# Four of the scan's eight channel tiles unsplit in the output projection, as whole fp32 products

## The diff under test

Channel tiles 0 to 3 of the scan's output (`WHOLE = 4`) are no longer split. The scan stage writes them, gated, to `y_whole` in fp32; `ys` keeps the other four. During attention's steps 5 and 6 ScalarE multiplies the four matching raw weight tiles with the norm's gain, in place. `whole_products` multiplies both in fp32, into the PSUM banks where the rest of the scan's sum is added. For the first token tile it runs in attention, half of the columns ahead of the last fold and half behind it; for the second at the start of the output stage. To this end attention's maxima and the output's scan sum share one PSUM tensor. `w_hi` now holds 12 tiles.

```diff
+WHOLE = 4
@@ stage_ssd, ScalarE
-                act.activation(t_hi[:, c, part * 512:(part + 1) * 512], gated[:, n % 2], ACT.Copy).then_inc(hi_done, 1)
+                if part:
+                    act.activation(t_hi[:, c], gated[:], ACT.Copy).then_inc(hi_done, 1)
...
-                act.activation(squares[:, n % 2], gated[:, n % 2], ACT.Square).then_inc(squared, 1)
+                act.activation(squares[:, n % 2], gated_half(n), ACT.Square).then_inc(squared, 1)
@@ stage_ssd, VectorE
-                dve.wait_ge(hi_done, n + 1)
-                dve.tensor_tensor(t_lo[:, c, cut], gated[:, n % 2], t_hi[:, c, cut].bitcast(F32),
-                                  ALU.subtract).then_inc(lo_done, 1)
+                if part:
+                    dve.wait_ge(hi_done, n // 2 + 1)
+                    dve.tensor_tensor(t_lo[:, c], gated[:], t_hi[:, c].bitcast(F32), ALU.subtract).then_inc(lo_done, 1)
@@ new
+def whole_products(pe, ps_ssd, y_whole, w_raw, w_early, n, c):
+    at = n * D_MODEL + c * 512
+    for k in range(KD, KD + WHOLE):
+        pe.matmul(ps_ssd[:, at:at + 512], y_whole[:, n, k - KD], w_raw[:, w_early.index(k), c * 512:(c + 1) * 512],
+                  start=(k == KD), stop=False)
@@ stage_attention, TensorE
+            def first_products(c):
+                pe.wait_ge(w_scaled, WHOLE)
+                pe.wait_ge(chunk_top, N_CH * GROUPS_ALL)
+                whole_products(pe, ps_ssd, y_whole, w_raw, w_early, 0, c)
...
                     if st.fold and u == fold_at(st):
+                        if not st.scores:
+                            first_products(0)
                         fold_group(st)
+                        if not st.scores:
+                            first_products(1)
@@ stage_attention, ScalarE
+                    if st.m in (5, 6) and u in (4, 8):
+                        k = KD + 2 * (st.m - 5) + (u == 8)
+                        act.wait_ge(w_landed[k], 16)
+                        act.activation(w_raw[:, w_early.index(k)], w_raw[:, w_early.index(k)], ACT.Copy,
+                                       scale=keep["cols"][:, ROW_SSDG + k - KD:ROW_SSDG + k - KD + 1]).then_inc(
+                                           w_scaled, 1)
@@ stage_out
-    ssd_tiles, attn_tiles = list(range(KD, K2)), list(range(KD))
+    ssd_tiles, attn_tiles = list(range(KD + WHOLE, K2)), list(range(KD))
...
+            for c in range(2):
+                whole_products(pe, ps_low, y_whole, w_parts[0], w_early, 1, c)
             for n in range(OWN_TILES):
                 for k in ssd_tiles:
                     wait_split(k)
                     for c in range(2):
-                        done = products(n, c, k, ps_ssd[n], KD, K2 - 1)
+                        done = products(n, c, k, ps_ssd[n], None, K2 - 1)
                 done.then_inc(ssd_done, 1)
```

More of the change, by code:

```diff
@@ L1345, in by_head, with stage_ssd @@
     return x.rearrange("p (h d) -> p h d", d=HEAD_DIM)
-def stage_ssd(nc, sem, io, keep, dram, ys, first_loads):
+def stage_ssd(nc, sem, io, keep, dram, ys, y_whole, first_loads):
     f = Factors(keep["own_cols"])
@@ L1386, in stage_ssd @@
         inner, off = sb("inner", [P, 2, WIDTH]), sb("off", [P, 2, WIDTH])
-        squares, gated = sb("squares", [P, 2, 512]), sb("gated", [P, 2, 512])
+        squares, gated = sb("squares", [P, 2, 512]), sb("gated", [P, 512])
         gate_row, gate_bias = sb("gate_row", [1, D_MODEL]), sb("gate_bias", [1, D_MODEL])
@@ L1425, in stage_ssd, with gated_half @@
         halves = [(c, part) for c in (1, 0) for part in range(2)]
+        def gated_half(n):
+            c, part = halves[n]
+            return gated[:] if part else y_whole[:, c].rearrange("p m t -> p (m t)")
+        sb("below_keys", [P, 64])
         early = (sb("early_k", [P, TOK], F32R), sb("early_q", [P, 2, Q_PER_KV, P], F32R),
@@ L1832, in low_part @@
                 c, part = halves[n]
-                cut = slice(part * 512, (part + 1) * 512)
-                dve.wait_ge(hi_done, n + 1)
-                dve.tensor_tensor(t_lo[:, c, cut], gated[:, n % 2], t_hi[:, c, cut].bitcast(F32),
-                                  ALU.subtract).then_inc(lo_done, 1)
+                if part:
+                    dve.wait_ge(hi_done, n // 2 + 1)
+                    dve.tensor_tensor(t_lo[:, c], gated[:], t_hi[:, c].bitcast(F32), ALU.subtract).then_inc(lo_done, 1)
             for n, (c, part) in enumerate(halves):
                 dve.wait_ge(y_turned, n + 1)
-                if n >= 2:
+                if n == 3:
                     dve.wait_ge(squared, n - 1)
-                    dve.wait_ge(lo_done, n - 1)
-                dve.tensor_tensor(gated[:, n % 2].rearrange("p (m t) -> p m t", t=P),
+                    dve.wait_ge(lo_done, 1)
+                dve.tensor_tensor(gated_half(n).rearrange("p (m t) -> p m t", t=P),
                                   ps_b[n % 2][:].rearrange("p (m t) -> p m t", t=P),
@@ L1862, in queries_of, with stage_attention @@
     return dram["q"].rearrange("s (g r) d (n t) -> s n g d r t", r=Q_PER_KV, t=P)
-def stage_attention(nc, sem, io, keep, dram, ya, w_raw, w_early, w_landed, early, first_loads):
+def whole_products(pe, ps_ssd, y_whole, w_raw, w_early, n, c):
[3 more added lines that the diff above has]
+                  start=(k == KD), stop=False)
+def stage_attention(nc, sem, io, keep, dram, ya, y_whole, w_raw, w_early, w_landed, ps_ssd, early, first_loads):
     HEADS_Q = Q_PER_KV * P
@@ L1907, in stage_attention @@
         gated, recip = sb("gated", [P, 2 * P]), sb("recip", [P, 2 * P])
-        ps_max = ctx.enter_context(nc.psum_tensor("at_ps_max", [P, 2 * 1024], F32))
+        ps_max = ps_ssd
         ps_s = ctx.enter_context(nc.psum_tensor("at_ps_s", [P, 2 * HEADS_Q], F32))
@@ L1914, in stage_attention @@
                  "shift_done", "scored", "exp_done", "pv_used", "halves_done", "pool_added", "pool_sum", "dve_added",
-                 "sum_done", "folded", "read_fold", "recip_done", "gated_done", "o32_done", "hi_done", "lo_done")
+                 "sum_done", "folded", "read_fold", "recip_done", "gated_done", "o32_done", "hi_done", "lo_done", "w_scaled")
         (v_landed, ones_row, shift_blank, consts, max_scored, chunk_top, top_done, diag_done, spread_done,
@@ L1918, in stage_attention @@
          exp_done, pv_used, halves_done, pool_added, pool_sum, dve_added, sum_done, folded,
-         read_fold, recip_done, gated_done, o32_done, hi_done, lo_done) = [sem("at_" + x) for x in names]
+         read_fold, recip_done, gated_done, o32_done, hi_done, lo_done, w_scaled) = [sem("at_" + x) for x in names]
         early_k_landed, early_q_landed, q_odd_landed, q_shift_landed = first_loads
@@ L2365, in _, with stage_out @@
             steps(body)
-def stage_out(nc, sem, io, keep, dram, out, ya, ys, w_parts, w_early, w_landed):
+def stage_out(nc, sem, io, keep, dram, out, ya, ys, y_whole, w_parts, w_early, w_landed, ps_low):
     K2, HALF = 2 * WIDTH // P, 512
-    ssd_tiles, attn_tiles = list(range(KD, K2)), list(range(KD))
+    ssd_tiles, attn_tiles = list(range(KD + WHOLE, K2)), list(range(KD))
     order = ssd_tiles + attn_tiles
@@ L2383, in stage_out @@
         w_raw, w_lo = [{k: part[:, w_early.index(k)] for k in order} for part in w_parts]
-        w_hi = sb("w_hi", [P, K2, D_MODEL], F32R)
+        high = sb("w_hi", [P, len(order), D_MODEL], F32R)
+        w_hi = {k: high[:, n] for n, k in enumerate(order)}
         gate, final = sb("gate", [P, D_MODEL]), sb("final", [P, D_MODEL])
@@ L2389, in stage_out @@
         ss, rms, rstd = sb("ss", [P, OWN_TILES]), sb("rms", [P, OWN_TILES]), sb("rstd", [P, OWN_TILES])
-        ps_ssd, ps_attn = [[ctx.enter_context(nc.psum_tensor(f"ou_ps_{a}{n}", [P, 2 * HALF], F32))
-                            for n in range(OWN_TILES)] for a in ("ssd", "attn")]
+        ps_attn = [ctx.enter_context(nc.psum_tensor(f"ou_ps_attn{n}", [P, 2 * HALF], F32)) for n in range(OWN_TILES)]
+        ps_ssd = [ps_low[:, n * D_MODEL:(n + 1) * D_MODEL] for n in range(OWN_TILES)]
         names = ("gate_landed", "final_landed", "hi_done", "low_by_dve", "low_by_pool", "y_rms", "y_rstd", "ssd_done",
@@ L2419, in _ @@
                 pool.wait_ge(hi_done, order.index(k) + 1)
-                pool.tensor_tensor(w_lo[k], w_raw[k], w_hi[:, k].bitcast(F32), ALU.subtract).then_inc(
+                pool.tensor_tensor(w_lo[k], w_raw[k], w_hi[k].bitcast(F32), ALU.subtract).then_inc(
                     low_by_pool, 1)
@@ L2430, in wait_split @@
                 else:
-                    pe.wait_ge(low_by_dve, k - KD + 1 if k >= KD else KD + k // 2 + 1)
+                    pe.wait_ge(low_by_dve, k - KD - WHOLE + 1 if k >= KD else KD - WHOLE + k // 2 + 1)
             def products(n, c, k, bank, first, last):
-                y = (ya if k < KD else ys)[:, n]
-                for p, (a, w) in enumerate(((0, w_hi[:, k]), (0, w_lo[k]), (1, w_hi[:, k]))):
-                    done = pe.matmul(bank[:, c * HALF:(c + 1) * HALF], y[:, a, k % KD],
```

(23 more changed lines are left out.)

## The program it belongs to

```python
def merge_heads(o_attn, g_attn, y_ssd, z, ssd_norm_g, w_out):
    y_a = o_attn * jax.nn.silu(g_attn)
    y_s = rms_norm(y_ssd * jax.nn.silu(z), ssd_norm_g)
    return jnp.concatenate([y_a, y_s], axis=-1) @ w_out

# in hybrid_layer, then in reference
out_l = merge_heads(o_l, ga_l, y_l.reshape(bsz, L, SSD_WIDTH), z_l, ssd_norm_g, w_out)
new_lat = x_lat + g_l * out_l
return rms_norm(x_lat, final_g)
```

## Where the time went without the edit

| | before |
|---|---|
| median of 2 runs | 1010.44 us (1009.46 to 1011.43) |
| profiled execution, its own time | 1011.28 us |
| its span on the slowest core (core 0) | 1009.5 us |
| spans of the 8 cores | 991.5 to 1009.5 us |
| granted TensorE clock, mean of each core | 0.895 to 0.923 |
| busy: TensorE | 867.7 us (86%) |
| busy: VectorE | 635.5 us (63%) |
| busy: ScalarE | 398.3 us (39%) |
| busy: GpSimd | 179.3 us (18%) |

### Its profile

One profiled execution on the slowest core, in us unless ns is written; L12 is line 12 of the kernel. 1 busy time (PEld: TensorE's weight loads), 2 busy tenths in 40 slices (PEclk: granted clock), 3 DMA queues, 4 the chain that ended last, 5 costly groups with the idle time before them and its releaser, 6 DMA issues. The chain is left out here.

```text
span 1009.5 us, 11706 instructions; the slowest of 8 cores (991.5 to 1009.5 us)
## 1 busy us (share of the span) xinstructions
PE 867.7 (86%) x4389; PEld 634.1 (63%) x4389; DVE 635.5 (63%) x802; ACT 398.3 (39%) x732; POOL 179.3 (18%) x157
## 2 busy tenths in 40 slices
PE   4979899958999999999999575867689999999596
PEld 1278799946888888888888553534444433344285
DVE  2468997333864467545664448768766777866683
ACT  3286566231234334433434255500134444455441
POOL 0010111000100000000000000101326566666440
PEclk9877788868999999999999987879579999999799
DMA  8973222141353243423433489570563634000101
GB/s 246 305 230 91 59 58 67 55 104 35 75 142 104 68 126 79 125 75 99 119 86 105 128 272 300 201 220 0 140 131 108 177 107 131 11 11 6 67 18 42
DMA packets 103107, 114.11 MB, mean 113 GB/s; under 512 B 7273, under 2 KB 88073, under 8 KB 100619
## 3 DMA queue, kind: packets, MB, share of 16 engines
q1 hardware_dynamic: 86187, 96.06, 33.8%
q10 hardware_dynamic: 16864, 17.30, 5.0%
HBM read 88.93 MB, written 24.42 MB: 112 GB/s over the span
## 5 line engine op out<-in xcount | busy, mean ns | idle before, releaser
L708 PE MATMUL cm_acc<-h_hi,cm_w_hi 128*128 128x512 f32 (+1 forms) x400 | 151.0, 377 | 9.3 <-DVE first_lo L85 6.9
L709 PE MATMUL cm_acc<-h_lo,cm_w_hi 128*128 128x512 f32 (+1 forms) x400 | 149.2, 373 | 0.0
L2234 ACT ACTIVATE at_prob<-at_ps_s 128x512 f32<-128x512 f32 x144 | 80.6, 596 | 113.2 <-PE at_ps_s L2125 111.8
L2278 DVE TENSOR_REDUCE at_top<-at_ps_max 128x2 f32<-128x1024 f32 (+1 forms) x80 | 85.5, 1113 | 48.8 <-PE at_ps_max L2145 48.3
L1176 DVE SCALAR_TENSOR_TENSOR cm_y<-cm_cells,cols,cm_y 128x2336 f32<-128x2336 f32 x40 | 105.9, 2647 | 0.4
L710 PE MATMUL cm_acc<-h_hi,cm_w_lo 128*128 128x512 f32 (+1 forms) x280 | 103.1, 368 | 0.0
L708 PEld LDWEIGHTS cm_acc<-h_hi,cm_w_hi 128*128 128x128 f32 x400 | 77.1, 193 | 23.4 <-DVE first_lo L85 7.3
L2081 POOL TENSOR_TENSOR at_sum_pool<-at_sum_pool,at_prob 128x1024 f32<-128x1024 f32 x32 | 77.6, 2425 | 69.0 <-ACT at_prob L2234 67.7
L709 PEld LDWEIGHTS cm_acc<-h_lo,cm_w_hi 128*128 128x128 f32 x400 | 77.1, 193 | 12.0
L2172 PE MATMUL at_ps_o<-at_prob,at_v 128*64 128x512 f32 x288 | 81.4, 647 | 0.0
L708 PE MATMUL cm_small<-h_hi,cm_w_hi 128*128 128x256 f32 (+1 forms) x208 | 60.7, 292 | 7.4 <-issue 6.5
(11 more groups left out here) (282 smaller groups left out, 2013.6 us busy)
## 6 DMA issues: line engine op xcount, KB each, us to landing
cm_w_raw<-in_w_in_dram SPq DMA_DIRECT2D x27, 512.0 KB, 5.6
ow_xb<-xb_t SPq DMA_DIRECT2D x10, 1280.0 KB, 7.7
xb_t<-cm_y ACTq DMA_DIRECT2D x10, 1152.0 KB, 4.8
staging<-in_ada_w_dram SPq DMA_DIRECT2D x4, 2048.0 KB, 23.9
x_low<-in_x_t_dram SPq DMA_DIRECT2D x4, 2048.0 KB, 20.6
ou_early_raw<-in_w_out_dram SPq DMA_DIRECT2D x16, 512.0 KB, 7.7
first_w<-in_w_in_dram SPq DMA_DIRECT2D x9, 512.0 KB, 5.2
ow_sums<-cs_rows SPq DMA_DIRECT2D x2, 2048.0 KB, 18.8
```

The source lines that it names most:

```text
L708: pe.matmul(bank, w_hi[:, k], h_hi[:, k, tok:tok + width], start=(k == 0), stop=False)
L709: pe.matmul(bank, w_hi[:, k], h_lo[:, k, tok:tok + width], start=False, stop=False)
L2234: act.activation(pair_of(st.m, u // 2)[:, u % 2], ps_s[:, (u % 2) * HEADS_Q:(u % 2 + 1) * HEADS_Q], ACT.Exp).then_inc(exp_done, 1)
L2278: dve.tensor_reduce(top[:, r:r + 2, x:x + 1], pair, AX.X, ALU.max).then_inc(chunk_top, 1)
```

## Timing with the edit

The kernel now needs 0.92% less time.

| | before | after |
|---|---|---|
| median | 1008.92 us (13 runs) | 999.35 us (14 runs) |
| ratio after/before | | 0.9908, 95% interval 0.9884 to 0.9933 |
| profiled execution, its own time | 1011.28 us | 994.26 us |
| its spans, core by core | 991.5 to 1009.5 us | 983.6 to 992.5 us |
| mean granted TensorE clock of each core | 0.895 to 0.923 | 0.921 to 0.931 |

The ratio is worth 9.3 us (6.8 to 11.7): 1008.92 times 0.0092, 0.0067 and 0.0116. The ratios leave disturbed executions out, the medians do not.

A forecast was written before the change was run, and what follows sets the result against it. It took TensorE's nearly gapless products to set the output stage's end. 10.2 us from that stage, less 2.5 us for scalings, plus 1 us at the scan's end made 8.7 us faster: 1001.5 us, range 997 to 1007.

The forecast's parts named there:

- the price of an fp32 product: Output stage and last fold: an fp32 128x512 product takes 0.475 us, from comparable ones at 3.8 us for eight.
- the four scalings on ScalarE: Inside attention: four weight scalings of about 1.06 us each, charged 2.5 us in all.
- the clock: TensorE's clock around the output stage's start could shift the sum by some 2 us either way.
- the term's 3.8 us: Output stage's start: eight fp32 products take 3.8 us, 2.5 us of it filling the split wait, 1.3 us net.
- not 1.9: Ahead of attention's last fold: four fp32 products take 1.9 us and fit the 4.65 us gap.
- The 48 split products removed: Output stage: 48 of the scan's 96 split products go, at 0.227 to 0.258 us each, 11.5 us on the path.
- The output stage's first product starts 2.50 us earlier: Output stage's start: the opening fp32 products fill 2.5 us of the wait for the first weight tile's split.
- The scan's end: End of the scan stage: it loses two splits, worth an estimated 1 us.
- The prediction's path to no gain: Attention and output stage: scalings stall attention fully and fp32 products run at half clock; the kernel takes 1011.5 us.
- The 3 us it feared: Output stage, in the no-gain path: fp32 products at half the clock cost 3 us more.
- the 8 us: Attention, in the no-gain path: every scaling stalls it by its length and more, through the probability tiles' ring, 8 us.

## Afterwards

### Why the prediction was right, and where it was not

The forecast was 1001.5 us, from a sum of 8.7 us less than 1010.44 us (1001.7 us); measured were 999.35 us and a gain of 9.3 us (6.8 to 11.7). The mechanism held: products moved off the path into TensorE's idle time around attention's last fold. That the sum came out so close is luck, for three of its terms were wrong by 2.5 us or more and cancelled: the price of an fp32 product, the four scalings on ScalarE, and the clock, which had no term.

In what follows the output stage runs from its first instruction to the end, and the drain is the stretch ahead of it, from attention's last exponential. Both are medians of the eight cores. Some executions had stretches at a granted clock of 0.81 in the output stage; what these cost, by the pace of the products in them, is taken off.

**The main cause.** Eight of the sixteen fp32 products run in time in which TensorE would stand idle, around attention's last fold. With the same eight done there, thrown away and done again at the start of the output stage, the output stage takes 55.26 us; with them kept it takes 48.36 us. That is 6.9 us of the gain, and with the eight simply moved to the output stage the kernel took 1.0002 times the time of before. The second cause is the clock: with TensorE's idle time in the kernel before filled by products that nobody uses, its output stage fell from 55.98 to 54.04 us and its drain from 12.90 to 12.04 us, 2.8 us in all. What the change of form does by itself is a small loss. From that filled kernel to the one with fp32 products, filled but not hidden, the output stage grows from 54.04 to 55.26 us, of which 0.94 us lie in the last store. The three steps, with the drain: -2.80 + 1.22 - 6.90 = -8.5 us; with the scan's shorter end (-0.4 us), about -8.8 us.

**The fp32 product was priced at half its cost.** The prediction took eight products from a row of eight matmuls with 3.8 us busy, 0.475 us each. An fp32 product leaves two matmul records, so that row held four products. In the kernel after, the eight at the start of the output stage are 16 records and take 7.10 us, 0.89 us each at full clock: 3.3 us more than the term's 3.8 us. The Trainium skill says of this, in "FP8 and Floating Point Precision", TensorE Precision Notes, that true fp32 takes four passes through the array; the trace agrees, with 0.89 us against 0.227 us for a product of the split kind. So a whole fp32 product costs more than the three split ones that it replaces (0.68 us), and paid here only where it filled idle time. Four of them needed 3.7 us, not 1.9, ahead of the fold; the gap of 4.65 us still held them.

**The clock was a margin of 2 us and not a term.** The prediction read the first output product's 0.79 us after the idle time as a sign that the clock could shift the result by 2 us either way, and put it in the error instead of the sum. Before, the granted clock was 0.50 (1.2 GHz) from 5.3 to 7.3 us ahead of the output stage to 6.3 to 8.4 us into it; after, it is 1.00 (2.4 GHz) from the fold to the last product. The half clock had cost 2.0 us of TensorE's products in the output stage (a split product took 0.427 us at 0.50 and 0.227 us at 1.00) and, by the kernel before with its idle time filled, 0.9 us in the drain. The Trainium skill, "TensorE: Matmul & The Clock Gate", Part 1, says that the array falls to half clock when it has been idle and comes back after sustained work. The traces agree: of six kernels profiled, the three with the idle time around the fold filled show no 0.50 from there to the last product, and the three without show it on every core. With the first token tile's eight products left out of the kernel after, and nothing else changed, the output stage took 50.35 us instead of 48.36 us; by the pace of its products at half clock, 1.97 us of it is the clock's. So the clock gave back most of what the fp32 price had taken: +3.3 us for the price, -2.8 us for the clock as measured with the kernel before.

**The four scalings on ScalarE cost 0.03 us, not 2.5.** The prediction saw ScalarE idle for only 1.03 us between pairs of exponentials and TensorE waiting for them. But attention's two steps with the scalings took 27.72 and 20.84 us after, and 27.76 and 20.77 us before. The delay did arise. In the timeline of ScalarE of the kernel after (start, us, engine, line, operation [idle before <-releaser]) the scalings of attention's step 6 stand between two exponentials of a pair:

```profile
896.50 0.60 ACT L2260 ACTIVATE at_prob<-at_ps_s 128x512 f32<-128x512 f32 x1
896.99 1.14 ACT L2281 ACTIVATE ou_early_raw<-ou_early_raw,cols 128x1024 f32<-128x1024 f32 x1
898.03 1.19 ACT L2260 ACTIVATE at_prob<-at_ps_s 128x512 f32<-128x512 f32 x2
...
901.67 1.14 ACT L2281 ACTIVATE ou_early_raw<-ou_early_raw,cols 128x1024 f32<-128x1024 f32 x1
902.71 0.59 ACT L2260 ACTIVATE at_prob<-at_ps_s 128x512 f32<-128x512 f32 x1
904.19 0.60 ACT L2260 ACTIVATE at_prob<-at_ps_s 128x512 f32<-128x512 f32 x1 [0.89 <-PE at_ps_s L2140]
```

The same passage in the kernel before, same core:

```profile
906.79 1.09 ACT L2234 ACTIVATE at_prob<-at_ps_s 128x512 f32<-128x512 f32 x2 [1.04 <-PE at_ps_s L2125]
910.16 0.60 ACT L2234 ACTIVATE at_prob<-at_ps_s 128x512 f32<-128x512 f32 x1 [2.28 <-PE at_ps_s L2125]
```

The first scaling, 1.14 us long, was taken up by one such gap: counted from the step's first exponential, the seventh comes at 6.39 us in both kernels. The second was not: the tenth one comes at 10.48 us after and at 9.00 us before, 1.48 us late. The eleventh comes at 11.96 and 11.88 us: the wait of 2.28 us that ScalarE had there in any case, while TensorE did the fold, took the delay up. The error was to charge each scaling although it was about as long as the gap of 1.04 us that it fell into, and not to look at the whole step, whose longest gap is at the fold.

**Smaller terms.** The 48 split products removed were priced at 11.5 us; at full clock they are 10.9 us, and the rest of what fell away there is the clock's. The output stage's first product starts 2.50 us earlier in it, as forecast. The scan's end gave 0.37 us where 1 us was estimated. And 0.94 us were given back in a place that nobody had looked at, the last store (below). With these, the errors of the sum are -3.3 (fp32 price), +2.5 (scalings), +2.9 (clock: 2.0 in the output stage, 0.9 in the drain), -0.6 (split products), -0.6 (scan's end) and -0.9 us (store), together 0. The prediction's path to no gain, 1011.5 us, does not add up as written: 1010.44 - 10.2 + 8 + 3 is 1011.2 us, and 1010.2 us with the scan's 1 us. The 3 us it feared did come, but from the form of the product and not from the clock; the 8 us did not.

### What to carry to other kernels

When TensorE idles while other engines drain a stage, move products of the next stage there that need nothing from the drain, even in a dearer form: the saving is the work taken off the path, and the granted clock that the next stage then starts with comes on top. No run put split products there, which would need their weights split by then; whether that gains more is open. Count an fp32 product as two records when you price it from a row. Before charging a new instruction on a side engine, compare its length with the waits of that engine right behind it and with the longest one in the whole step.

### What the runs showed of the hardware

The last store of the output takes about 1 us longer in all four kernels with the unsplit tiles than in the two without: from the last product to the end it is 8.56 against 7.62 us. The DMA view's issue row of the kernel after, over its last 12 us (core 5; out<-in, queue, kind, count, KB, us to landing), and the queues' rows (packets, MB, share of 16 engines):

```profile
q10 hardware_dynamic: 144, 0.52, 10.6%
q14 instruction: 1, 0.01, 0.2%
...
out_dram<-ou_x ACTq DMA_DIRECT2D x1, 512.0 KB, 3.6
```

The kernel before, over its last 9.5 us (core 0):

```profile
q10 hardware_dynamic: 144, 0.52, 13.3%
...
out_dram<-ou_x ACTq DMA_DIRECT2D x1, 512.0 KB, 2.6
```

In the kernel after, one packet of 8,192 bytes of the instruction queue lies inside the store, 2.2 us before the end on all eight cores; before, the last such packet comes 14 us before the end, ahead of the store. The other kernels follow the same line. So the place of this packet may cost 0.94 us; no run moved it, and that it is the cause is only argued.

How far the half clock reached into the output stage differed. It lasted 13.65 us on all cores of the kernel before, where TensorE idles another 2.5 us at the start of the stage, but 10.24 us on seven of the eight cores of each of two kernels that left the gap around the fold idle and began the stage at once with fp32 products (13.65 us on the eighth). No run tested that the early start is the reason. What it cost follows from the products that lay in it: 4.3 us of TensorE's products before, 3.1 us in the kernel with all sixteen fp32 products in the output stage, 4.0 us in the one with eight left out, which is a loss of 2.0, 1.5 and 2.0 us.

A third granted clock, 0.81, showed on all cores in the four experiments' output stages, for 6 to 15 us at a time, whether the gaps were filled or not. It slowed a split product from 0.227 to 0.263 us and a record of an fp32 product from 0.429 to 0.525 us, and cost 1.5 to 2.1 us in the stage (median of the cores). The Trainium skill, "TensorE: Matmul & The Clock Gate", Part 1, names such a share, 13/16, as a limiter that acts when three or more cores of a die run dense matmuls; the rows of 0.81 agree with that level, and no run here varied the number of busy cores. The profiles of before and after show none of it in the output stage, with as many cores at work, and in the experiments it ended while TensorE was still busy; so the number of busy cores alone does not say when it comes.
